# Two blocks of semaphores taken in turn, in place of a barrier with clears at each stage's end

### What is the reference?

```python
for l in range(DEPTH):                     # DEPTH = 2
    m_ctx = (silu(c_ctx) @ mod_w[l] + mod_b[l])[None, None, :]
    y_p, (k_l, v_l, s_l) = trunk_layer(y_p, m_ctx, l, p, None)                  # 128 tokens
    m_lat = (silu(c) @ mod_w[l] + mod_b[l])[:, None, :]
    y_s, _ = trunk_layer(y_s, m_lat, l, p, (cache_k[:, l], cache_v[:, l], state[:, l]))   # 512 tokens

def trunk_layer(x, mod, l, p, ctx):
    sh_a, sc_a, g_a, sh_f, sc_f, g_f = split(mod, 6)
    h = x * (1.0 + sc_a) + sh_a
    mix, new_ctx = token_mixer(h, l, p, ctx)   # differential attention + gated conv + bidirectional scan
    x = layer_norm(ALPHA * x + g_a * mix, ln_g[0], ln_b[0])
    h = x * (1.0 + sc_f) + sh_f
    ff = peer(h, peer_wq, peer_keys, peer_u, peer_v)
    return layer_norm(ALPHA * x + g_f * ff, ln_g[1], ln_b[1]), new_ctx

def peer(h, ...):      # for each token: 8 heads, each picks 16 of 16384 experts
    ue, ve = u_tab[idx], v_tab[idx]            # rows gathered from HBM
    act = gelu(einsum('td,thkd->thk', h, ue))
    return einsum('thk,thkd->td', g * act, ve)
```

### What does the change do?

Every stage takes its semaphores, by number, from one of two fixed blocks of 60, in turn. The barrier or barriers with GpSimd's drain and clears at a stage's end are gone. At the start of each stage SyncE clears the whole block that the stage before used. Since GpSimd is no longer drained, it waits for its own counted steps at the end of a projection stage.

```diff
+STAGE_SEMS = 60
+STAGE_BASE = 256 - 2 * STAGE_SEMS
+STAGES = itertools.count()
...
 def stage(nc, *names):
-    with ExitStack() as ctx:
-        sems = [ctx.enter_context(nc.semaphore(fresh(n))) for n in names]
-        nums = sorted(s.num for s in sems)
-        starts = [n for n in nums if n - 1 not in nums]
-        ends = [n + 1 for n in nums if n + 1 not in nums]
-        with nc.Block(no_gpsimd_drain=True) as block:
-            yield block, sems
-        for a, b in zip(starts, ends):
-            nc.all_engine_barrier(sems_to_clear=range(a, b))
+    n = next(STAGES)
+    base, other = (STAGE_BASE + STAGE_SEMS * (j % 2) for j in (n, n + 1))
+    assert len(names) <= STAGE_SEMS
+    sems = [nc.alloc_semaphore(fresh(name), base + j) for j, name in enumerate(names)]
+    with nc.Block(no_gpsimd_drain=True) as block:
+        yield block, sems, range(other, other + STAGE_SEMS)
+    for sem in sems:
+        nc.release_semaphore(sem)
...
             @block.sync
             def _(sp):
+                sp.sem_clear(left)
                 beside.load(sp)
...
                 beside.pool_last(pool, step)
+                if step.n:
+                    pool.wait_ge(pool_steps, step.n)
```

More of the change, by code:

```diff
@@ L191, in projections @@
                    f"{name}_pool", f"{name}_turned",
-                   f"{name}_next", *[f"{name}_{n}" for n in beside.names]) as (block, sems):
+                   f"{name}_next", *[f"{name}_{n}" for n in beside.names]) as (block, sems, left):
             w_loaded, tile_done, slot_free = sems[0:2], sems[2], sems[3:7]
@@ L441, in begin @@
         with stage(nc, *[f"be_w{i}" for i in range(FIRST_CHUNKS)], "be_cond", "be_lb", "be_x", "be_copied", "be_bias", "be_vec", "be_zero", "be_silu",
-                   "be_tile", "be_sum", "be_rows", "be_exp", "be_dve", "be_lbrows", "be_lbout", "be_mod", "be_tp", "be_high", "be_low", "be_first") as (block, sems):
+                   "be_tile", "be_sum", "be_rows", "be_exp", "be_dve", "be_lbrows", "be_lbout", "be_mod", "be_tp", "be_high", "be_low", "be_first") as (block, sems, left):
             w_loaded = sems[0:FIRST_CHUNKS]
@@ L770, in attention_core @@
                    "ac_exp", "ac_mixed", "ac_tp", "ac_ptc", "ac_pv", "ac_out", "ac_dve", "ac_next",
-                   "ac_silu", "ac_modw", "ac_modb", "ac_modtile", "ac_modsum", "ac_modout0", "ac_modout1") as (block, sems):
+                   "ac_silu", "ac_modw", "ac_modb", "ac_modtile", "ac_modsum", "ac_modout0", "ac_modout1") as (block, sems, left):
             (scored, biased, exped, mixed, transposed,
@@ L1276, in scan @@
                    "sc_side", "sc_x", "sc_zero", "sc_a", "sc_w", "sc_o", "sc_state", "sc_dve", "sc_out",
-                   "sc_rest", "sc_carried") as (block, sems):
+                   "sc_rest", "sc_carried") as (block, sems, left):
             (loaded, gate_ready, ln_done, high_done, low_done, spans, exped, turned, kdec_done,
@@ L1625, in experts @@
                    "ex_nlow", "ex_stored", "ex_hroot", "ex_head", "ex_n", "ex_h", "ex_htp", "ex_hhigh", "ex_hlow",
-                   "ex_kept", "ex_gfirst") as (block, sems):
+                   "ex_kept", "ex_gfirst") as (block, sems, left):
             (loaded, raw_in, high_done, low_done, asked, turned, scored, dotted, v_used, gelu_done,
@@ L2658, in context_in @@
                    "ci_ot", "ci_ms", "ci_root", "ci_lamsum", "ci_lamexp", "ci_sigmoid", "ci_refined", "ci_head", "ci_ln", "ci_high", "ci_modsum",
-                   "ci_modout0", "ci_modout1", "ci_out", "ci_pads", "ci_conv", "ci_qk", "ci_hturned", "ci_ht") as (block, sems):
+                   "ci_modout0", "ci_modout1", "ci_out", "ci_pads", "ci_conv", "ci_qk", "ci_hturned", "ci_ht") as (block, sems, left):
             w_in_s, free = sems[0:4], sems[4:4 + CTX_BANKS]
@@ L2998, in context_out @@
                    "co_ms", "co_root", "co_ready", "co_turned", "co_ot", "co_var", "co_vroot", "co_xready", "co_out", "co_h", "co_hturned", "co_ht", "co_qt",
-                   "co_scored", "co_listed") as (block, sems):
+                   "co_scored", "co_listed") as (block, sems, left):
             w_in_s, free = sems[0:4], sems[4:4 + CTX_BANKS]
```

### What does the profiler show before the change?

How to read it: one execution, slowest core, us unless ns; L and a number is a source line. 1 busy time by engine, 2 the same in 40 slices (tenths; PEclk the granted TensorE clock), 3 DMA queues, 4 the chain that set the end, 5 groups by cost and what they waited for, 6 DMA issues and landing times. The chain is left out here.

```text
span 6353.6 us, 92326 instructions
## 1 busy us (share of the span) xinstructions
PE 5330.7 (84%) x34024; PEld 3653.6 (58%) x34024; DVE 4249.6 (67%) x8349; ACT 2378.9 (37%) x5563; POOL 1901.1 (30%) x1837
## 2 busy tenths in 40 slices
PE   7979889997868888888789798899988788888886
PEld 6759777776753333333277687777766533333332
DVE  3147676886687777767731476768876877777777
ACT  1123672223414444444412136622243244444444
POOL 0002434432223333333300034244312333333332
PEclk8989999999989999999999899999989899999999
DMA  8833117866559999999976431278626699999998
GB/s 342 322 150 135 63 63 256 302 244 215 193 212 420 421 421 421 420 417 417 416 278 230 156 131 60 79 254 296 239 100 215 250 421 421 421 421 419 418 416 344
DMA packets 296533, 1813.71 MB, mean 285 GB/s; under 512 B 35120, under 2 KB 58864, under 8 KB 141940
## 3 DMA queue, kind: packets, MB, share of 16 engines
q0 software_dynamic: 221184, 1342.28, 53.1%
q1 hardware_dynamic: 74902, 465.54, 19.2%
HBM read 1792.74 MB, written 17.04 MB: 285 GB/s over the span
## 5 line engine op out<-in xcount | busy, mean ns | idle before, releaser
L2115 PE MATMUL ex_ps_y<-early,peer_small 128*128 128x512 f32 x1632 | 793.4, 615 | 201.5 <-ACT peer_small L2065 199.0
L2115 PE MATMUL ex_ps_y<-ring,peer_small 128*128 128x512 f32 x1632 | 788.8, 611 | 197.0 <-ACT peer_small L2065 195.0
L1956 DVE CUSTOM_DVE_ANT_0 early<-early,ex_ps_h 128x1024 f32<-128x1024 f32 x408 | 498.0, 1220 | 301.8 <-DMA early<-in_peer_uv,ex_index 298.0
L1956 DVE CUSTOM_DVE_ANT_0 ring<-ring,ex_ps_h 128x1024 f32<-128x1024 f32 x408 | 497.8, 1220 | 282.6 <-DMA ring<-in_peer_uv,ex_index 279.2
L2057 ACT ACTIVATE ex_act<-ex_dot 128x1 f32<-128x1 f32 x1024 | 205.5, 201 | 1261.4 <-DVE ex_dot L1956 1260.2
L2115 PEld LDWEIGHTS ex_ps_y<-early,peer_small 128*128 128x128 f32 x1632 | 288.4, 193 | 625.1 <-issue 624.7
L2115 PEld LDWEIGHTS ex_ps_y<-ring,peer_small 128*128 128x128 f32 x1632 | 285.6, 191 | 616.8 <-issue 616.5
L1692 POOL DMA_INDIRECT early<-in_peer_uv,ex_index x408 | 394.0, 966 | 642.0 <-PE ex_ps_y L2115 567.7
L1692 POOL DMA_INDIRECT ring<-in_peer_uv,ex_index x408 | 389.3, 954 | 645.4 <-PE ex_ps_y L2115 583.5
L2353 POOL DMA_INDIRECT ctx_rows<-in_peer_uv,ctx_iu x256 | 308.6, 1205 | 822.6 <-DMA rec_bounds<-lb_rows 256.2
L2361 POOL DMA_INDIRECT ctx_rows<-in_peer_uv,ctx_iv x256 | 317.9, 1242 | 744.5 <-DVE ctx_y L2390 359.6
(11 more groups left out here) (575 smaller groups left out, 12955.0 us busy)
## 6 DMA issues: line engine op xcount, KB each, us to landing
ring<-in_w_in SPq DMA_DIRECT2D x75, 2048.0 KB, 9.3
ci_w<-in_w_in SPq DMA_DIRECT2D x35, 2048.0 KB, 10.3
ring<-in_w_branch SPq DMA_DIRECT2D x23, 2048.0 KB, 9.1
ring<-in_mod_w SPq DMA_DIRECT2D x22, 2048.0 KB, 8.3
room<-in_peer_wq SPq DMA_DIRECT2D x14, 1024.0 KB, 25.6
co_w<-in_w_out SPq DMA_DIRECT2D x4, 2048.0 KB, 14.9
ring<-in_peer_wq SPq DMA_DIRECT2D x4, 2048.0 KB, 13.7
co_w<-in_peer_wq SPq DMA_DIRECT2D x4, 2048.0 KB, 8.2
```

Source lines behind the costliest of these rows:

```text
L1956: V.tensor_tensor_reduce(out=row, in0=row, in1=ps_h[:], scale=1.0, scalar=0.0, op0=ALU.mult, op1=ALU.add, accum_out=dot[n % 2][:, s:s + 1] ...
L2115: last = nc.tensor.matmul(ps_y[n % 2][:, c:c + 512], diag[s % DIAGS], v_row[slot(n, s)][:, c:c + 512], start=s == 0, stop=s == TOPK - 1)
```

### What were the times without the change?

| | |
|---|---|
| time, median of 3 (lowest, highest) | 6351.77 us (6347.83, 6353.91) |
| span of the profiled execution | 6353.6 us |
| instructions | 92326 |
| TensorE busy | 5330.7 us (84%) |
| VectorE busy | 4249.6 us (67%) |
| ScalarE busy | 2378.9 us (37%) |
| GpSimd busy | 1901.1 us (30%) |
| DMA | 1813.71 MB, mean 285 GB/s |
| expert stages | about 1845 to 3233 us and 4975 to 6350 us, at about 420 GB/s |

### Did it help?

The edit saved 1.2% of the run time.

The changed kernel took 6276.98 us (median of 4, 6270.87 to 6281.4) against 6350.8 us of the kernel before (median of 4, 6347.83 to 6353.91): 73.8 us less, ratio 0.9882 with a 95% interval of 0.9868 to 0.9896. It is faster by 1.2%, clear of the noise, and its median lies 1.0 us under the low end of the forecast range. Its profiled execution has a span of 6273.1 us, against 6353.6 us.

A forecast was written before the change was run, and what follows sets the result against it. The prediction held that no engine bounds the kernel at stage boundaries, where all five stop. It took 6351.8 us, less 64 for barriers, plus 3 for clears and 3 for returning gather waits: about 6293 us, range 6278 to 6312.

The forecast's parts named there:

- no engine bounds the kernel at these places: At stage boundaries all five engines stop; at one such boundary the gap is 5.3 us.
- nearly all of the barriers' time lies on the path: Barriers with clears at stage ends hold all engines alike, so removing them takes about 64 us off.
- The time taken off, 64 us: Barriers with clears at stage ends: SyncE waits 64.5 us there in all, so about 64 us off.
- the row: Profile row of SyncE's waits in the barriers with clears: 64.5 us in all, 85 times.
- the long drains wait for gathers under way: GpSimd's long drains in stage-end barriers, up to 4212 ns, wait for gathers the next stage needn't await at once.
- +3 us given back: After the change, a little of the long drains returns where VectorE waits for the same gathers: some +3 us.
- +3 us for SyncE's clear: One clear ahead of each stage's first load, estimated 0.3 us, 8 us in 29 stages, perhaps a third on the path.
- The sum: Whole kernel: 6351.8 - 64 + 6 = about 6293 us, with a range of 6278 to 6312.
- The strongest way to the other side: At stage boundaries, no long-drain gain, slow clears and late loads outweigh short barriers: near 6370 us; slower by over 0.2%: 0.02.

### Why was the prediction right in its direction, wrong on the long drains and too small?

The main cause of the measured outcome is the time that the barriers with drain and clears took at the end of each stage, all engines stopped: 70.9 us in the kernel before, nothing in the kernel after, of 73.8 us gained in all. It has two parts of nearly equal size, 86 short barriers of 0.43 us each (37.2 us) and twelve long drains on GpSimd (33.7 us).

- **That no engine bounds the kernel at these places, and nearly all of the barriers' time lies on the path.** This held. Between the recurrent merge and the convolution of layer 1 the gap in all engines shrank from 5.3 to 0.36 us, and the expert stages kept their length within 0.7 us and moved as a whole.
- **The time taken off, 64 us, by what SyncE waited in the barriers.** Too small by 6.4 us, or 6.9 us against the 64 us used: the row counts SyncE's idle time, not the short stretches of its own drain and event instructions between those waits. Counted from the last release of the block's barrier to the last release of the barriers with clears it is 70.9 us.
- **That the long drains wait for gathers under way.** Wrong, and this is the step of the mechanism that failed. During them no engine worked and no DMA packet moved; the last gather had landed 2 to 36 us before. Such a drain took about 82 ns more for each more gather issued since the drain before: 5, 16, 40, 50 and 51 gathers gave 456, 1366, 3312, 4131 and 4212 ns. Moved ahead of the block's end in a kernel with one barrier per stage, the drain still took 3314 ns for 40 gathers that had all landed, while the barriers fell from 53.0 to 21.3 us and the kernel from 6345.5 to 6307.4 us. A drain that does start with gathers in flight waits for them too, but in the kernel before that was so only in the expert stages, in drains that the change left in place.
- **+3 us given back, because VectorE would then wait for the same gathers.** This followed from the wrong mechanism. There were no gathers to wait for, so the term should have been nothing; the changed kernel gained 73.8 and, measured again, 77.4 us where its barriers had cost 70.9.
- **+3 us for SyncE's clear, taken at 0.3 us of which a third counts.** A clear of 60 semaphores took SyncE 0.124 us, 3.6 us in 29 stages. With nine clears in place of one the kernel took 6279.8 us; set against two measurements of the changed kernel that is 4 to 13 us for eight clears more, so one costs some 0.5 to 1.6 us in all. By that the term was two to six times too big, but the intervals are wide enough that 3 us can't be ruled out.
- **The sum.** Some 58 us (64 less the two additions of 3 us) were forecast and 73.8 measured: some 7 us from the barriers' size, up to 6 us from two additions of which little or nothing was there, and 3 us in the bodies of the stages. With those three the median fell 1.0 us below the low end, 6278 us. The range allowed for things that could come back and hardly for a saving above the row's sum.
- **The strongest way to the other side**, 6370 us, in which nothing of the long drains is won, and clears at SyncE's head and late loads cost more than the short barriers. It didn't happen: all of the long drains was won, and even nine clears at the head of each stage cost only 4 to 13 us more than one.

What of the body of the stages differs is not shown to be the change's doing. The second context scan of layer 2 took 45.96 us before and 37.34 us after. The stretch before, and then the two of two executions of the changed kernel (length, busy us of PE, PEld, DVE, ACT, POOL with counts, granted TensorE clock, DMA share, GB/s):

```profile
3521.95:3567.91 45.96, 31.23 (x540) 25.15 (x540) 24.93 (x43) 18.75 (x36) 5.20 (x6) 0.71 0.16 59
```
```profile
3491.57:3528.91 37.34, 25.91 (x540) 20.88 (x540) 24.84 (x43) 18.65 (x36) 5.35 (x6) 0.86 0.19 72
```
```profile
3492.58:3530.13 37.55, 25.98 (x540) 20.83 (x540) 24.84 (x43) 18.66 (x36) 5.35 (x6) 0.86 0.19 72
```

Before, the same 540 products were busy for 31.23 us at a granted clock of 0.71; after it for 25.9 us at 0.86. The clock has two levels, 1.2 and 2.4 GHz, and the scan has TensorE stopping and starting, so part of the stretch falls at the lower one. But the first latent scan of layer 2 went the other way (102.9 to 108.5 us), and the last one of layer 2 took 105.8 and 110.8 us in two executions of the very same changed kernel, both at 0.95. The Trainium skill, TensorE: Matmul & The Clock Gate, section What's actually happening, says that the point at which the clock rises depends on where the first product lands against a window that runs freely, and so varies from run to run. The two traces of the changed kernel don't show that: in each of the eight scan stages their granted clocks agree to 0.01, while the eight took 586.7 and 596.5 us. That difference of 9.8 us is not the clock's, and its cause stays open. Kernels with a second barrier came out 1 to 8 us slower than their barriers explain, those without 3 to 7 us faster; with a spread of up to 24 us between runs of one kernel, that isn't settled.

### What carries over to other kernels?

Between stages, count from the last release of one barrier to the last release of the next, on all engines, not one engine's idle row: that is what a barrier costs, and it explained the result to 3 us here and to within 8 us in six other measurements. Read how long GpSimd's drain takes and how many gathers stand before it; a drain that can't be avoided costs little if GpSimd makes it on its own, ahead of the barrier, while others work. Clears are cheap on an engine whose next instruction nobody waits for, and two blocks of semaphores in turn allow them there.

### What did the runs show of the hardware?

- A GpSimd drain behind 5 to 51 gathers took about 82 ns for each gather issued since the drain before, even when all had landed: 4212 ns for 51, mostly 34 ns when there were none. Why 94 gathers gave only 3477 ns isn't known.
- A GpSimd drain that starts with gathers in flight ends 2.1 to 2.5 us after their last packet: 7.4 to 8.5 us where GpSimd was drained early in the projection stages, 21.6 and 26.5 us in the expert stages of the kernel before.
- A barrier of all five engines costs 0.37 us with semaphores alone, 0.43 us on the mean with drain and small ranges to clear (long drains' excess taken off), 0.71 us where GpSimd clears 60 semaphores at once.
- The same clear of 60 semaphores takes GpSimd 352 ns and SyncE 124 ns. Merging 86 barriers into 29 therefore saved 17.9 us of barrier time; 57 barriers fewer at 0.43 us each would be 24.5 us.
